# A two-layer decoder on eight cores: layer 1's queries in three parts, its VectorE and TensorE work in another order, and layer 0's scores and probability transposes side by side

## The chip, the cores and the metric

The kernel runs on the eight cores of one Trainium2 chip. Each core has a matrix engine (TensorE, PE in the views), a vector engine (VectorE, DVE), an engine for functions of one input (ScalarE, ACT), a general engine (GpSimd, POOL) and a queue that issues transfers (SyncE, SP). Each engine works through its own list in order; semaphores tie the lists together. The metric is the device time of the slowest core, in microseconds (us). The cores exchange nothing here: each computes the output of 128 tokens from its own inputs.

## The reference

A sequence of 1024 tokens of width 1024 goes through two layers. Layer 0 mixes retention heads and dilated window attention, layer 1 is a sliding window of 128 keys with grouped queries and sinks; an MLP with a squared ReLU stands behind each.

```python
for layer in range(DEPTH):
    h = rmsnorm(x, norm_mix[layer])
    if layer % 2 == 0:
        x = x + even_mixer(...)       # retention and dilated attention
    else:
        x = x + swa_mixer(...)
    h = rmsnorm(x, norm_mlp[layer])
    x = x + square(relu(h @ w_up[layer])) @ w_down[layer]

def swa_mixer(h, ...):                # layer 1: 16 query heads, 4 key heads of 64
    q, k, v = split(h @ w_qkv + b_qkv)
    q, k = rope(rmsnorm(q, q_gain)), rope(rmsnorm(k, k_gain))
    s = (q @ k.T) * 64 ** -0.5        # keys at distance 0 to 127
    m = max(rowmax(s), sink)
    p = exp(s - m)
    o = p @ v / (rowsum(p) + exp(sink - m))
    return from_heads(o) @ w_out
```

## The kernel before

Every core computes layer 0 for its own 128 tokens and the 128 before them, and layer 1 for its own. A product of float32 values is made of three products of rounded parts: `three` issues high by high, low by high and high by low. So each block of weights, a chunk of 128 x 2048 (1 MB), comes by a transfer into one of a few `raw` buffers, ScalarE rounds it (`W_hi`, line 1020) and VectorE takes the remainder (`W_lo`, line 1389), for some chunks with GpSimd. This is a split. The chunks of layer 1 from Q2 on are in the list `ALONE` and are split by VectorE without GpSimd. A `raw` buffer is free for the next transfer when the split on VectorE is done; a slot of `W_hi` and `W_lo` is free when TensorE has used it (`CHUNK_USED`). Names of chunks: Q0 to Q3 are layer 1's query weights, OB0 to OB3 its output projection, UB and DB the two sides of its MLP; `after("OB0")` is the chunk that takes OB0's slot, UB0a, and so on.

The order of every engine's work is written out by hand. Two places matter here.

In layer 0, four tiles of values (DV 4 to 7) are projected in 32 steps, each of three products. Between them stand the scores of eight pairs of units (`scores(w)`) and the transposes of their probabilities (`turn_probs(u)`, 16 units), at the steps that the table `during` names:

```python
for w in range(2, 7):
    during[6 + 4 * w] = [lambda w=w: scores(w)]
for u in range(n_units // 2):
    during[13 + 2 * u] = [lambda u=u: turn_probs(u)]
```

For each unit VectorE takes the maxima, ScalarE the exponentials, VectorE normalises, TensorE transposes, ScalarE copies the result (`probs_T`).

In layer 1, TensorE projects keys and values of two tiles (KV 7, KV 6) and then the queries in two halves of eight heads (Q 0 with the chunks Q0 and Q1, Q 1 with Q2 and Q3). VectorE adds the bias (`add_bias`), rotates (`queries1`), sums the squares that ScalarE made (`query_squares`) and asks GpSimd for the inverse root (`ask` and `power`). TensorE transposes the queries (`turn_queries1`), and then works through four groups of four heads: scores (`scores1`), maxima and exponentials on VectorE and ScalarE, transposes (`turn_probs1`), values (`values1`), division by the sum on VectorE (`normalise1`), transposes (`turn_out1`), split (`out1`, `out1_lo`). Of the output projection `project_out1(g)` does one group at a time, both halves of the columns (512 each). The sums then go into `X`, times the gain into `xn` (`add_sums`), through transposes (`norm_turn`) into the two parts of the next input (`norm_hi`, `norm_lo`), and the MLP begins (`up1(0)`). In the last MLP `up1(j)` and `down1(j-1)` alternate, with a split for each of their four chunks; `hidden_lo1(j)` makes the lower half of a hidden tile.

## Time and profile before

| | us |
|---|---|
| median of 3 runs | 619.96 |
| lowest, highest | 601.05, 622.36 |
| the profiled execution | 599.3 |
| its span on the slowest core, core 7 | 597.5 |
| spans of all cores | 592.1 to 597.5 |
| TensorE busy | 565.8 (95%) |
| VectorE busy | 400.9 (67%) |
| ScalarE busy | 317.2 (53%) |
| GpSimd busy | 189.1 (32%) |

The times of all rows are microseconds from the start of core 7's span in the profiled execution. The row of one matmul tells its start and a modelled length; matmuls overlap, so the distance of two starts says more about the pace than the length. "Idle before" is the time in which the engine stood still ahead of the row, and the name behind the arrow is what ended it.

### The profile page before, as it was taken

The page shows a single profiled execution, that of the slowest core. Times are in us where ns is not written, and L with a number is a line of the kernel's source. Part 1 is how long each engine was busy: PE and PEld are TensorE (multiplying, and loading weights), DVE is VectorE, ACT ScalarE, POOL GpSimd, SP SyncE. Part 2 cuts the span into 40 slices and gives each one's busy share as a digit, 9 for nine tenths or more (in the row PEclk, how much of TensorE's full clock was granted, in tenths as well). Part 3 has the DMA queues.
Part 4 walks back from the last instruction along what each step waited for, and adds up shares of the span by engine and source line. Part 5 has one row for each costly group of instructions (what it writes and reads, how often), then busy time and mean ns, then how long its engine had stood idle before and what let it go on. Part 6 is the DMA issues. An engine that isn't in the chain of part 4 may idle for free.

```text
span 597.5 us, 8467 instructions; the slowest of 8 cores (592.1 to 597.5 us)
## 1 busy us (share of the span) xinstructions
PE 565.8 (95%) x3392; PEld 470.9 (79%) x3392; DVE 400.9 (67%) x603; ACT 317.2 (53%) x378; POOL 189.1 (32%) x97
## 2 busy tenths in 40 slices
PE   0999999999999999999999999999999898999996
PEld 0889899888886678878888888888786676888875
DVE  6666746647875555477764446774668787989884
ACT  4694564421726555346444535644355855787771
POOL 2403895214431000004574566674612200000000
PEclk9999999999999899999999999999999999999999
DMA  8867643330141403749956546756333254999980
GB/s 243 299 210 241 233 161 142 141 124 18 26 186 72 143 2 113 276 128 322 362 207 226 190 154 236 273 194 268 144 109 138 72 213 176 321 331 344 344 312 35
DMA packets 17030, 115.42 MB, mean 193 GB/s; under 512 B 2016, under 2 KB 2272, under 8 KB 3552
## 3 DMA queue, kind: packets, MB, share of 16 engines
q1 hardware_dynamic: 15552, 108.98, 52.2%
q10 hardware_dynamic: 1440, 5.90, 2.9%
q8 instruction: 27, 0.44, 0.3%
q14 instruction: 11, 0.09, 0.0%
HBM read 114.35 MB, written 0.52 MB: 192 GB/s over the span
## 4 chain that ended last, share of the span: by engine, by line
PE 73%; DVE 8%; POOL 7%; DMA 6%; ACT 4%; issue 2%; SPq 0%; DVEq 0%; ACTq 0%
PE ps L446 17%; PE ps L448 16%; PE ps L447 16%; PE ps L815 9%; DMA raw<-w_in 5%; PE ps L814 4%; DVE W_lo L1389 3%; POOL W_lo L1959 3%; POOL st L1966 2%; PE ps L698 2%; PE ps L683 1%; PE ps L811 1%; ACT W_hi L1020 1%; PE ps L671 1%; DMA raw<-xs_in 1%
## 5 line engine op out<-in xcount | busy, mean ns | idle before, releaser
L1389 DVE TENSOR_TENSOR W_lo<-raw,W_hi 128x1280 fp32r<-128x1280 f32 (+1 forms) x95 | 194.4, 2060 | 67.5 <-ACT W_hi L1020 67.4
L1020 ACT ACTIVATE W_hi<-raw 128x2048 fp32r<-128x2048 f32 x95 | 179.4, 1911 | 58.2 <-DMA raw<-w_in 35.4
L1959 POOL TENSOR_TENSOR W_lo<-raw,W_hi 128x768 fp32r<-128x768 f32 x47 | 138.4, 2960 | 182.7 <-ACT W_hi L1020 182.7
L446 PE MATMUL ps<-W_hi,hT_hi 128*128 128x512 f32 (+1 forms) x256 | 95.3, 372 | 15.5 <-DVE hT_lo L1397 14.3
L447 PE MATMUL ps<-W_lo,hT_hi 128*128 128x512 f32 (+1 forms) x256 | 92.2, 360 | 0.0
L448 PE MATMUL ps<-W_hi,hT_lo 128*128 128x512 f32 (+1 forms) x256 | 92.2, 360 | 0.0
L815 PE MATMUL ps<-H_both,W_hi 128*128 128x512 f32 x224 | 79.9, 396 | 0.0
L446 PE MATMUL ps<-W_hi,a_hi 128*128 128x512 f32 x192 | 75.6, 394 | 3.4 <-DVE a_lo L1924 2.5
L448 PE MATMUL ps<-W_hi,a_lo 128*128 128x512 f32 x192 | 74.8, 389 | 0.0
L447 PE MATMUL ps<-W_lo,a_hi 128*128 128x512 f32 x192 | 74.8, 389 | 0.0
L446 PEld LDWEIGHTS ps<-W_hi,hT_hi 128*128 128x128 f32 x256 | 49.2, 192 | 27.3 <-issue 21.3
L1966 POOL TENSOR_TENSOR st<-st 128x8 f32<-128x8 f32 (+3 forms) x21 | 34.3, 1636 | 93.2 <-DVE st L1404 93.0
L814 PE MATMUL ps<-H_both,W_lo 128*128 128x256 f32 x224 | 62.6, 279 | 0.0
L448 PEld LDWEIGHTS ps<-W_hi,hT_lo 128*128 128x128 f32 x256 | 49.2, 192 | 7.2
L447 PEld LDWEIGHTS ps<-W_lo,hT_hi 128*128 128x128 f32 x256 | 49.3, 193 | 5.8
L815 PEld LDWEIGHTS ps<-H_both,W_hi 128*128 128x128 f32 x224 | 42.0, 188 | 8.6
L446 PEld LDWEIGHTS ps<-W_hi,a_hi 128*128 128x128 f32 x192 | 36.0, 188 | 11.8 <-DVE a_lo L1924 3.8
L814 PEld LDWEIGHTS ps<-H_both,W_lo 128*128 128x128 f32 x224 | 42.2, 189 | 1.7 <-DVE H_both L1704 0.3
L448 PEld LDWEIGHTS ps<-W_hi,a_lo 128*128 128x128 f32 x192 | 36.0, 188 | 7.7
L447 PEld LDWEIGHTS ps<-W_lo,a_hi 128*128 128x128 f32 x192 | 36.1, 188 | 7.3
L1269 ACT ACTIVATE relu<-ps 128x512 f32<-128x512 f32 x16 | 9.5, 594 | 38.6 <-PE ps L815 38.6
L1274 ACT ACTIVATE a_hi<-relu 128x512 fp32r<-128x512 f32 x16 | 10.1, 633 | 36.2 <-DVE relu L1756 36.2
(223 smaller groups left out, 886.1 us busy)
## 6 DMA issues: line engine op xcount, KB each, us to landing
raw<-w_in SPq DMA_DIRECT2D x92, 1024.0 KB, 6.7
raw<-xs_in SPq DMA_DIRECT2D x7, 1024.0 KB, 6.6
raw<-xt_in SPq DMA_DIRECT2D x3, 1024.0 KB, 8.3
nlm<-nlm_in ACTq DMA_DIRECT2D x2, 1024.0 KB, 6.1
gB<-gains_in ACTq DMA_DIRECT2D x3, 512.0 KB, 4.9
raw<-xt_in SPq DMA_DIRECT2D x2, 512.0 KB, 9.6
X<-xs_in ACTq DMA_DIRECT2D x1, 1024.0 KB, 8.1
bias<-bias_in ACTq DMA_DIRECT2D x1, 768.0 KB, 6.9
```

What stands on the lines that cost most here:

```text
L446: mm(o, a[0], b[0], start=first, stop=False)
L447: mm(o, a[0], b[1], start=False, stop=False)
L448: return mm(o, a[1], b[0], start=False, stop=last)
L698: last = mm(o[HD * e:HD * (e + 1), CQ * c0:CQ * c1], V[:, tile, HD * (2 * p + e):HD * (2 * p + e + 1)], PT0[i][:, c0:c1, e, k, CQ * p:CQ * ...
L814: mm(o[:, 0:2 * P], lo, H_hi[:, d, :], start=False, stop=False)
L815: last = mm(o, hi, H_both[:, d, :, :], start=False, stop=d == KD - 1)
L1020: A(W_hi_of[W_AT[w]], src, ACT.Copy).then_inc(w_hi, 1)
L1269: A(relu0[:, j % 2, :].rearrange("p (f n) -> p f n", f=2), ps[:, b:b + 2, 2 * P:4 * P], ACT.Copy).then_inc(u_half, 1)
L1274: A(a0_hi[:, j % 2, :, :].rearrange("p f n -> p (f n)"), relu0[:, j % 2, :], ACT.Copy).then_inc(a_hi, 1)
L1389: E.tensor_tensor(W_lo_of[s][:, c], raws[RAW_AT[RI[name]]][:, c], W_hi_of[s][:, c].bitcast(f32), ALU.subtract).then_inc(w_lo_dve, 1)
L1959: E.tensor_tensor(W_lo_of[s][:, c], raws[RAW_AT[RI[name]]][:, c], W_hi_of[s][:, c].bitcast(f32), ALU.subtract).then_inc(w_lo_pool, 1)
L1966: E.tensor_tensor(dst, dst, neghalf[:, 0:dst.shape[-1]], ALU.pow).then_inc(pow_done, 1)
```

## The change

The query heads of layer 1 are done in three parts of 4, 4 and 8 heads (`Q_PARTS`); the first two use the two halves of the columns of Q0 and Q1, so their products are 256 columns wide. The bias, the squares, the rotation, the root and the transposes follow the parts, with a place in the sum's buffer for each. The pieces of the output projection are single triples (`out_piece(k, c)`: block k, half c) and are written out one by one among the other steps. VectorE asks for the root of the third norm (`ask_rstd`) ahead of the splits and takes the answer later; the splits of Q2, Q3, OB0 to OB3 and of the first MLP chunks stand at other places in its list and in ScalarE's. The last sum is done in halves (`add_last`, `gain_last`). In the last round of the last MLP, VectorE makes the lower half of the hidden tile between two splits, and ScalarE does the upper half of one chunk ahead of the relu; the slot of each `UB?a` is free after half of its product (`uba_used`). In layer 0, scores 2 to 6 stand one step later, and the transposes of two units stand together with them. Which engine splits which chunk stays as it was.

```diff
 for w in range(2, 7):
-    during[6 + 4 * w] = [lambda w=w: scores(w)]
+    during[7 + 4 * w] = [lambda w=w: scores(w)]
 for u in range(n_units // 2):
-    during[13 + 2 * u] = [lambda u=u: turn_probs(u)]
+    at = 15 + 4 * (u // 2)
+    during[at] = during.get(at, []) + [lambda u=u: turn_probs(u)]
...
+Q_PARTS = [(0, 4), (4, 4), (8, 8)]
...
-            project1(("Q", 0), ("Q0", "Q1"), 1, True, lambda d: d == 5 and turn_keys1(1, 1))
+            project1(("Q", 0), ("Q0", "Q1"), 1, True, ks=range(0, 5), width=256)
+            turn_keys1(1, 1)
+            project1(("Q", 0), ("Q0", "Q1"), 1, True, ks=range(5, 8), width=256)
...
+            def out_piece(k, c):
+
+                g = k // 2
+                pe.wait_ge(z_max, 1)
+                pe.wait_ge(m1_ready, g + 1)
+                chunk("OB%d" % g)
+                w = 1024 * (k % 2) + 512 * c
+                last = three(ps[:, 2 + c, :], (m1_hi[:, k, :], m1_lo[:, k, :]), pair("OB%d" % g, w, w + 512), k == 0, k == KD - 1)
```

In VectorE's list for layer 1's attention:

```diff
-            both_norms(2, 1, ACC_OA + 1, (1, 0), (rn[:, 1:2], rn[:, 0:1]))
-            dve.wait_ge(n_sq, 3)
-            rsqrt(rn[:, 2:3], mn[:, 2:3], lambda: split("Q2"))
+            both_norms(2, 1, ACC_OA + 1, (1, 0), (rn[:, 1:2], rn[:, 0:1]), lambda: ask_rstd(2), lambda: split("Q2"))
+            answer()
...
-            keys1(1, 1, lambda: split("Q3"))
+            ask_rstd(3)
+            keys1(1, 1)
...
+            maxima1(0, lambda: query_scale(0, scale0))
+            split("Q3")
+            scale1 = query_squares(1)
+            maxima1(1, lambda: query_scale(1, scale1))
             split("OB0")
+            add_bias(2)
+            queries1(2)
             normalise1(0)
...
+            split(after("OB0"))
+            add_last(0)
+            gain_last(0)
             split(after("OB1"))
+            norm_lo(4, 4, H1_hi[:, :, :], H1_lo[:, :, :], 0)
+            add_last(1)
+            gain_last(1)
```

In the rounds of the last MLP, VectorE:

```diff
                 split(after("UB%da" % j))
+                if j == N1 - 1:
+                    hidden_lo1(j)
                 if j >= 1:
                     split(after("UB%db" % j))
                     split(after("DB%da" % (j - 1)))
-                    hidden_lo1(j)
+                    if j < N1 - 1:
+                        hidden_lo1(j)
```

In the same rounds, ScalarE:

```diff
+                if j == N1 - 1:
+                    split(after("UB%da" % j))
                 if j < N1:
                     act.wait_ge(u_done, n + 1)
```

Three places as the built programs have them. The first is TensorE in layer 0 around steps 12 to 15. L505 is the last transpose of the queries and keys, L683 (after the change L685) the probability transposes, L671 (L673) the scores, L446 to L448 (L448 to L450) the three products. Before:

```order
955 L505 MATMUL ps<-const,kn 128x128 x3
956 L446 MATMUL ps<-W_hi,hT_hi 128x512
957 L447 MATMUL ps<-W_lo,hT_hi 128x512
958 L448 MATMUL ps<-W_hi,hT_lo 128x512
959 L683 MATMUL ps<-const,Pm_113 128x128 [waits stack_act,p_ready]
960 L683 MATMUL ps<-const,Pm_113 128x128 x3
961 L446 MATMUL ps<-W_hi,hT_hi 128x512
962 L447 MATMUL ps<-W_lo,hT_hi 128x512
963 L448 MATMUL ps<-W_hi,hT_lo 128x512
964 L671 MATMUL ps<-kT_109,qT_110 32x128 [waits s_max]
```

After:

```order
962 L448 MATMUL ps<-W_hi,hT_hi 128x512
963 L449 MATMUL ps<-W_lo,hT_hi 128x512
964 L450 MATMUL ps<-W_hi,hT_lo 128x512
965 L673 MATMUL ps<-kT_109,qT_110 32x128 [waits s_max]
966 L673 MATMUL ps<-kT_109,qT_110 32x128 x7
967 L673 MATMUL ps<-kT_109,qT_110 32x384 x8
968 L685 MATMUL ps<-const,Pm_113 128x128 [waits stack_act,p_ready]
969 L685 MATMUL ps<-const,Pm_113 128x128 x3
970 L685 MATMUL ps<-const,Pm_114 128x128 [waits p_ready]
971 L685 MATMUL ps<-const,Pm_114 128x128 x3
972 L448 MATMUL ps<-W_hi,hT_hi 128x512
```

The first probability transposes moved from behind step 12 to behind step 14 and the scores, and the second set stands right behind the first.

The second place is VectorE in layer 1 from the last operation on the first part of the queries to the first maxima (L1850, after the change L1909). L1812 (L1868) sums the squares, L1389 is a split, L1830 adds the bias of the next part. Before:

```order
403 L1808 TENSOR_TENSOR Gq<-ropeA,ropeB 128x8x16 [waits l1_sq,dve_step]
404 L1812 TENSOR_REDUCE st<-sqq 128x8
405 L1404 TENSOR_SCALAR st<-st 128x8 [waits dve_step]
406 L1389 TENSOR_TENSOR W_lo<-raw_73,W_hi 128x2048 [waits w_hi]
407 L1850 ISA Z_119,st<-ps,swm 128x256 [waits z_done,swm_full]
```

After:

```order
403 L1861 TENSOR_TENSOR Gq<-ropeA,ropeB 128x4x16 [waits l1_sq,dve_step]
404 L1868 TENSOR_REDUCE st<-sqq 128x4 [waits l1_sq]
405 L1437 TENSOR_SCALAR st<-st 128x4 [waits sq_read]
406 L1830 SCALAR_TENSOR_TENSOR Gq<-ps,st,bias 128x256 [waits gemm_done]
407 L1856 TENSOR_TENSOR ropeA<-Gq,qtab 128x64 [waits b_added]
408 L1857 TENSOR_TENSOR ropeB<-Gq,qtab 128x4x8
409 L1858 TENSOR_TENSOR ropeB<-Gq,qtab 128x4x8
410 L1861 TENSOR_TENSOR Gq<-ropeA,ropeB 128x4x16 [waits l1_sq,dve_step]
411 L1909 ISA Z_119,st<-ps,swm 128x256 [waits z_done,swm_full]
```

The split of OB0 is gone from between the query's squares and the first maxima, and the bias and the rotation of the second part, of 256 columns, stand there.

The third place is VectorE from the last piece of layer 1's attention (L1880, after the change L1939) to the splits ahead of the MLP's first square. L1693 (L1720) is a sum into X, L1699 (L1726) the gain, L1704 (L1749) the lower half of the norm, L1389 (L1422) a split. Before:

```order
479 L1880 TENSOR_TENSOR m_lo<-ps,m_hi 128x256 [waits m1_hi_done]
480 L1389 TENSOR_TENSOR W_lo<-raw_74,W_hi 128x2048 [waits w_hi]
481 L1693 TENSOR_TENSOR X<-ps,X 128x512 [waits acc_done,g_full]
482 L1699 TENSOR_TENSOR xn<-X,gB 128x512 [waits x_added]
483 L1704 TENSOR_TENSOR H_lo<-ps,H_hi 128x512 [waits nT_hi]
484 L1693 TENSOR_TENSOR X<-ps,X 128x512 [waits acc_done]
485 L1699 TENSOR_TENSOR xn<-X,gB 128x512 [waits x_added]
486 L1704 TENSOR_TENSOR H_lo<-ps,H_hi 128x512 [waits nT_hi]
487 L1389 TENSOR_TENSOR W_lo<-raw_73,W_hi 128x2048 [waits w_hi] x2
```

After:

```order
487 L1939 TENSOR_TENSOR m_lo<-ps,m_hi 128x256 [waits m1_hi_done]
488 L1422 TENSOR_TENSOR W_lo<-raw_74,W_hi 128x2048 [waits w_hi]
489 L1720 TENSOR_TENSOR X<-ps,X 128x512 [waits acc_done]
490 L1726 TENSOR_TENSOR xn<-X,gB 128x512 [waits x_added,g_full]
491 L1422 TENSOR_TENSOR W_lo<-raw_74,W_hi 128x2048 [waits w_hi]
492 L1749 TENSOR_TENSOR H_lo<-ps,H_hi 128x512 [waits nT_hi]
493 L1720 TENSOR_TENSOR X<-ps,X 128x512 [waits acc_done]
494 L1726 TENSOR_TENSOR xn<-X,gB 128x512 [waits x_added,g_full]
495 L1749 TENSOR_TENSOR H_lo<-ps,H_hi 128x512 [waits nT_hi]
496 L1422 TENSOR_TENSOR W_lo<-raw_73,W_hi 128x2048 [waits w_hi] x2
```

Where one split stood ahead of the first sum there are now two, UB0a's ahead of it and UB0b's behind its gain, ahead of the lower half that the MLP's first product takes.

## Rows read from the trace of the kernel before

**Rows 1.** The page, part 1: engine, busy us, share of the span, instructions.
```profile
PE 565.8 (95%) x3392; PEld 470.9 (79%) x3392; DVE 400.9 (67%) x603; ACT 317.2 (53%) x378; POOL 189.1 (32%) x97
```

**Rows 2.** The view by core: span and mean granted clock.
```profile
core 2: 596.5 us, clock 1.000
...
core 7: 597.5 us, clock 0.997
```

**Rows 3.** TensorE's waits: who waited for whom, us in total, times, longest.
```profile
PE ps L446 <- DVE a_lo L1924: 2.5, 3, 1.6
PE ps L683 <- ACT kT L1065: 1.8, 1, 1.8
PE ps L858 <- DVE k1n L1840: 1.3, 1, 1.3
PE ps L851 <- DVE Gq L1808: 1.1, 1, 1.1
PE ps L888 <- ACT PT L1328: 1.0, 1, 1.0
PE ps L908 <- DVE o1n L1874: 1.0, 3, 0.5
PE ps L758 <- DVE xn L1699: 0.9, 1, 0.9
...
PE ps L446 <- DVE H_lo L1704: 0.7, 1, 0.7
...
PE ps L888 <- ACT Z L1319: 0.4, 1, 0.4
```

**Rows 4.** Busy time by engine, clock, DMA share, GB/s; DMA issues; 500 to 580.
```profile
500.00:580.00 80.00, 79.46 (x364) 64.92 (x362) 69.36 (x45) 59.34 (x44) 0.00 (x0) 1.00 0.92 313
...
raw<-w_in SPq DMA_DIRECT2D x24, 1024.0 KB, 11.7
```

**Rows 5.** TensorE in order of time, layer 0: start, us, instruction, idle before.
```profile
194.77 0.87 PE L683 MATMUL ps<-const,Pm 128*128 128x128 f32 x4 [1.81 <-ACT kT L1065]
...
198.61 0.50 PE L446 MATMUL ps<-W_hi,hT_hi 128*128 128x512 f32 x1
...
199.77 0.48 PE L446 MATMUL ps<-W_hi,hT_hi 128*128 128x512 f32 x1
```

**Rows 6.** TensorE in order of time, where 256 columns give way to 512.
```profile
61.68 0.28 PE L448 MATMUL ps<-W_hi,hT_lo 128*128 128x256 f32 x1
61.80 0.40 PE L446 MATMUL ps<-W_hi,hT_hi 128*128 128x512 f32 x1
62.03 0.40 PE L447 MATMUL ps<-W_lo,hT_hi 128*128 128x512 f32 x1
```

**Rows 7.** Busy time by engine, granted clock, DMA; two stretches of layer 0.
```profile
192.00:200.00 8.00, 6.18 (x53) 3.70 (x52) 6.35 (x17) 3.53 (x8) 0.00 (x0) 0.79 0.34 122
...
219.30:228.40 9.10, 9.10 (x172) 7.89 (x171) 5.78 (x18) 6.82 (x17) 0.00 (x0) 1.00 0.01 2
```

**Rows 8.** VectorE in order of time, where layer 1's attention begins.
```profile
444.10 0.69 DVE L1704 TENSOR_TENSOR H_both<-ps,H_both 128x512 fp32r<-128x512 f32 x1 [2.67 <-ACT H_both L1250]
...
448.31 0.48 DVE L1783 SCALAR_TENSOR_TENSOR Gk<-ps,st,bias 128x256 f32<-128x256 f32 x1 [0.67 <-POOL st L1966]
...
450.57 2.28 DVE L1389 TENSOR_TENSOR W_lo<-raw,W_hi 128x2048 fp32r<-128x2048 f32 x1
```

**Rows 9.** TensorE in order of time, layer 1's attention.
```profile
461.67 1.14 PE L876 MATMUL ps<-kT,qT 64*128 64x256 f32 x8
...
481.99 1.03 PE L888 MATMUL ps<-const,Z 128*128 128x128 f32 x8
482.86 1.90 PE L901 MATMUL ps<-V,PT 128*128 128x65 f32 x16
...
498.74 0.50 PE L446 MATMUL ps<-W_hi,H_hi 128*128 128x512 f32 x1 [0.72 <-DVE H_lo L1704]
```

**Rows 10.** GpSimd in order of time: the root for the first half of the queries.
```profile
461.04 3.61 POOL L1966 TENSOR_TENSOR st<-st 128x8 f32<-128x8 f32 x1 [4.11 <-DVE st L1404]
```

More of the change, by code:

```diff
@@ L836, in _, with project1 @@
                      lambda: pe.wait_ge(a_lo, j + 2), both_turns(2, (1, 0)))
-            def project1(key, names, i, first, ready=lambda d: None, ks=range(KD)):
-                return project(key, names, 512, lambda d: 512 * d,
+            def project1(key, names, i, first, ready=lambda d: None, ks=range(KD), width=512, at=0):
+                return project(key, names, width, lambda d: 512 * d + at,
                                lambda d: (H_hi[:, d, P * i:P * (i + 1)], H_lo[:, d, P * i:P * (i + 1)]), ks, first, ready)
@@ L848, in turn_queries1 @@
             def turn_queries1(i):
+                h0, nh = Q_PARTS[i]
                 pe.wait_ge(q1_ready, i + 1)
-                for c in range(4):
-                    last = nc.tensor.transpose(ps[:, 6 + i, P * c:P * (c + 1)],
-                                               Gq[:, 512 * i + P * c:512 * i + P * (c + 1)], ident)
+                if i == 2:
+                    pe.wait_ge(t1_copied, 4)
+                for c in range(nh // 2):
+                    last = nc.tensor.transpose(ps[:, (6, 7, 7)[i], P * c:P * (c + 1)],
+                                               Gq[:, HD * h0 + P * c:HD * h0 + P * (c + 1)], ident)
                 last.then_inc(t1_done, 1)
@@ L962, in up1 @@
+            out_piece(6, 1)
+            out_piece(7, 1)
+            for d in range(0, 2):
+                up_step(0, d)
+            norm_turn(4, 1, 4, 1)
+            for d in range(2, 8):
+                up_step(0, d)
             def up1(j, middle=None):
@@ L1245, in mean_square_x, with norm_hi @@
                   accum_out=mn[:, n:n + 1]).then_inc(n_sq, 1)
-            def norm_hi(n, bank, dst):
-                for c in range(2):
+            def norm_hi(n, bank, dst, halves=(0, 1)):
+                for c in halves:
                     act.wait_ge(nT_done, 2 * n + c + 1)
@@ L1301, in copy_keys1 @@
                 A(kT1[:, :, P * i:P * (i + 1)], ps[:, 4 + i, :].rearrange("p (h n) -> p h n", h=KVH), ACT.Copy).then_inc(t1_copied, 1)
-            squares1(kb_added, 1, sqk[:, 1, :], Gk[:, 1, :])
-            squares1(kb_added, 2, sqk[:, 0, :], Gk[:, 0, :])
-            split("OB0")
-            copy_keys1(1, 1)
-            split("OB1")
-            squares1(b_added, 3, sqq[:, :], Gq[:, 0:512])
-            copy_keys1(0, 2)
-            copy_queries1(0)
-            split("OB2")
             def probs1(g):
@@ L1332, in out1 @@
                 A(m1_hi[:, 2 * g:2 * g + 2, :], ps[:, 6 + g % 2, 0:256].rearrange("p (j n) -> p j n", j=2), ACT.Copy).then_inc(m1_hi_done, 1)
+            squares1(kb_added, 1, sqk[:, 1, :], Gk[:, 1, :])
+            squares1(kb_added, 2, sqk[:, 0, :], Gk[:, 0, :])
+            copy_keys1(1, 1)
+            split("OB0")
+            query_squares1(0)
+            copy_keys1(0, 2)
+            copy_queries1(0)
+            query_squares1(1)
+            copy_queries1(1)
             probs1(0)
-            copy_queries1(1)
+            split("OB1")
             probs_T1(0)
             probs1(1)
+            query_squares1(2)
+            probs_T1(1)
+            copy_queries1(2)
+            out1(0)
+            split("OB2")
             probs1(2)
-            probs_T1(1)
-            out1(0)
+            out1(1)
+            probs_T1(2)
             probs1(3)
-            probs_T1(2)
             split("OB3")
-            out1(1)
             probs_T1(3)
+            out1(2)
             split(after("OB0"))
-            out1(2)
+            out1(3)
             split(after("OB1"))
-            out1(3)
-            act.wait_ge(zv_done, KVH)
+            norm_hi(4, 4, H1_hi[:, :, :], (0,))
             split(after("OB2"))
-            norm_hi(4, 4, H1_hi[:, :, :])
+            norm_hi(4, 4, H1_hi[:, :, :], (1,))
             split(after("OB3"))
@@ L1369, in _ @@
                     A(relu1[:, j % 2, :], ps[:, 2 + j % 2, :], ACT.Relu).then_inc(u_read, 1)
-                    split(after("UB%da" % j))
+                    if j < N1 - 1:
+                        split(after("UB%da" % j))
                     if j >= 1:
@@ L1705, in norm_lo, with both_norms @@
                                 ALU.subtract).then_inc(nT_lo, 1)
-            def both_norms(n0, m, done, tiles, scales=(None, None)):
+            def both_norms(n0, m, done, tiles, scales=(None, None), summed=lambda: None, meanwhile=lambda: None):
                 def low(h):
@@ L1910, in _ @@
             out1_lo(2)
-            split(after("OB0"))
             normalise1(3)
             out1_lo(3)
+            split(after("OB0"))
+            add_last(0)
+            gain_last(0)
             split(after("OB1"))
-            add_sums(4, 1, 2, ACC_OB - 1, norm=2, between=lambda c: c == 1 and norm_lo(4, 4, H1_hi[:, :, :], H1_lo[:, :, :], 0))
+            norm_lo(4, 4, H1_hi[:, :, :], H1_lo[:, :, :], 0)
+            add_last(1)
+            gain_last(1)
             norm_lo(4, 4, H1_hi[:, :, :], H1_lo[:, :, :], 1)
```

210 lines of the change are left out of this document (119 added, 91 removed), and 2 rows, old and new, of the table CHUNK_USED.

## The prediction

> **What bounds the kernel now.** I read the page first: TensorE is busy for 95% of the span [rows 1], so a change of order can only win TensorE's waits, time at a low clock, or its own extra instructions. The view by core gives the scale: each core runs on its own, the slowest is core 7 with 597.5 us, and core 2 stands 1.0 below it [rows 2]; the execution took 599.3, so 1.8 us lie around the span. The view of waits then says where TensorE stands still [rows 3]: 1.8 once in layer 0 (the probability transposes, line 683), 6.4 in layer 1's attention (lines 858, 851, 888 twice, 908, 758 and the first up product of layer 1's MLP), and 2.5 in the last MLP, of which one wait is 1.6. The first load's 14.3 us and the other waits are out of the change's reach. Up to the last MLP TensorE sets the pace, and a wait taken away moves all that follows. In the last MLP it shares that with the weights: from 500 to 580 the DMA engines are 0.92 busy with 24 loads of 1 MB [rows 4], so there a gain lasts only if the loads start earlier too.
>
> **Layer 0.** While DV tiles 4 to 7 are projected (32 steps of three products), the first probability transpose stands at step 13 and waits 1.81 us for a copy on ScalarE, which is late because it stands behind the exponentials [rows 5]. In the new order steps 13 and 14 (six products of 0.23 us, a pitch that the two kinds of rows in [rows 6] show: 0.12 for 256 columns, 0.23 for 512) and scores(2) go first, so TensorE comes to that transpose some 2.4 us later, when the copy is long done. Scores(2) itself asks for the maxima of units 0 and 1, and the trace puts the transpose's wait down to the copy alone, not to them. The wait goes whole: 1.8 us on every core. On core 7 the wait was followed by a stretch at half clock: the window from 192 to 200 shows a granted clock of 0.79, a mean of the two levels [rows 5, 7]. From the transpose at 194.77 to the triple at 199.77 there are 5.0 us; at the full clock I count 0.35+0.35 for two sets of transposes, 1.4 for six products, 1.0 for the scores and some 0.5 of changes between them, 3.3 to 3.4. So core 7 can win 1.6 more. Core 2 has no such stretch (its mean clock is 1.000), so it can't.
>
> The clustering by itself I cost at almost nothing. A change between the two kinds of product costs about 0.1 us (the first product after transposes lasts 0.48, after scores 0.50, within a stream 0.40: [rows 5]); 13 places become 5, but eight transposes in a row also lose the cover of the stream that one set of four has. I take 0.2 of gain, between -0.3 and +0.8. VectorE's and ScalarE's chain for a pair of units has the whole distance between two clusters (twelve products at 0.23 and two microseconds of small ones, 4.8 us), as it has now. Layer 0 in sum: 2.0 us on a core with a steady clock, 3.6 on core 7.
>
> Here a rule stands against the change. The trace shows that small products and transposes alone, packed for nine microseconds (219.3 to 228.4), leave the granted clock at 1.00 [rows 7]. The Trainium skill (TensorE: Matmul & The Clock Gate, Part 4: PE-mode transpose) says that transposes don't count as activity for the clock in the same way. By that rule the new clusters would lower the clock; by the row they don't. It comes back as a rival.
>
> **Layer 1, up to the first scores.** Today VectorE asks for the second norm's root after both lower halves of the transposed input, and then splits Q2 (2.28 us) before it takes the answer; the key bias starts at 448.31. Then Q3's split of 2.28 us stands inside the first key chain [rows 8]. The change asks right after the sums, some 5 us earlier, does Q2's split in the hole before the last lower half, and moves Q3's split behind the first maxima. The key bias then starts at about 445.0, right after the last lower half, which is at 444.10 now (and comes 0.2 later, because Q3's upper half now stands on ScalarE before that copy); the first keys are ready some 5 us earlier, the second are tied to the end of their product and come about 4.5 earlier. The 1.3 us wait for keys goes. Query part 0 has half the columns, which saves some 0.6 us of bias, squares and rotation. So the first scores start near 456.6 in place of 461.67 [rows 9]. GpSimd's root for them may take the 3.61 us that the first query root takes now [rows 10]: asked for at 455.6 it is there at 459.2 and is wanted only after the maxima, at 459.4.
>
> The parts cost TensorE little: 48 products of 256 columns at 0.12 for 24 of 512 at 0.23 are 5.8 for 5.5, **0.3 us more**, and five more changes of kind are some 0.5.
>
> **Layer 1, from the third part on.** Here a new wait is made. VectorE's queue now holds Q3's split behind maxima 0 and OB0's behind maxima 1; behind OB0's stand the bias and the rotation of the third query part (eight heads). Its product ends at about 468.3, the rotated queries come at 470.1, and TensorE, which comes at 469.1, waits about 1.1, and then 0.4 for the first normalised output. Scores(2) starts at about 471.3, where it starts at 469.32 now. So of 5 us won at the start 2 are lost. From there on I lay the pieces of the output projection between the chains: 16 triples at 0.7 (11.0), two sets of eight transposes (2.0), three sets of values (5.6), two of scores (2.2) [rows 9], the small transposes and changes (some 1.7), 22.5 us in all. They cover the waits of lines 888 and 908. Two waits stay: UB0a's split stands ahead of the first sum (0.4), and UB0b's split of 2.28 stands ahead of the lower half of the norm, for which TensorE's first up product waits 1.0. The walk puts that product at 471.3 + 22.5 + 1.4 = 495.2 in place of 498.74 [rows 9], 3.5 earlier. A count by waits is lower: 6.4 now, 1.1 + 0.4 + 0.4 + 0.4 + 1.0 = 3.3 later (one 0.4 is the wait for the first exponentials), less 0.3 of extra work: 2.8. I take **3.0**. Bounds: all of the 6.4 less 0.3 plus what the walk has too much, some 6; and, if VectorE's chains come 2.28 later at one more place, 0.7.
>
> **The last MLP.** UB1a's split, which frees the buffer from which the 24 loads follow one another, comes right after the lower half of the norm in both orders, so the stream moves with the products and keeps the gain. UB2b's load comes some 4 us nearer to it than now (its buffer is freed by the delayed split of UB0b), into a gap of the DMA engines; I cost it at nothing, and at one load (3 us, 80 us for 24 with gaps) if the gap is gone. At the very end VectorE does DB7a's and DB7b's splits (2.28 each, as those of [rows 8]) and then the lower half of the last hidden tile; TensorE waits 1.6 for it [rows 3]. With the hidden tile between the two splits, it starts 2.2 earlier on six products that need DB7a alone (1.4 us) and then stands for DB7b at about the time at which it begins now. ScalarE now does DB7a's upper half before the relu, and waits there for that load; VectorE is in DB6b's split meanwhile, which covers it. I take **1.3**, between 0 and 1.5.
>
> **Sum.** Core 2: 596.5 - 2.0 - 3.0 - 1.3 = 590.2. Core 7: 597.5 - 3.6 - 3.0 - 1.3 = 589.6. A half-clock stretch that falls on another core by chance costs 1.6, as on core 7 now. So 590.2 + 1.8 = 592.0, which is 0.988 of 599.3. The median of the runs shown is 619.96, the lowest 601.05: the profiled execution lies 3.3% below that median. I carry the share over: 0.988 x 619.96 = **612.5**. One of three runs shown stood at the level of the profiled execution, and there the same share gives 592 to 594.
>
> **Rivals.**
> Loads take it back. If the stream of [rows 4] doesn't start earlier, because the split of UB1a comes late or UB2b's load joins its queue, the 3.0 of layer 1 is lost and the rest stays: 595.1, or 615.6. For it: TensorE waits for weights on core 7 already. Against: the buffers are freed by splits that move with the products. Chance 0.12.
> VectorE becomes the bound, **slower**. Seven splits of 2.28 us (Q3, OB0, OB1 with OB2, OB3, UB0a, UB0b) now stand ahead of something that TensorE waits for. If all came onto the path, 16.0 would take the place of the waits of 6.4; with 0.8 of extra work and the gains of layer 0 and of the end (3.3) that is +7.1, 606.4, or 627. It decides from the point where more than about four of the seven are bare. Against: by the walk TensorE has products of its own to do beside all but the last. Chance 0.08.
> The clock falls. If each of the four clusters brings a half-clock stretch of the price above (1.6), 6.4 are lost and layer 0 and 1 together give little: 598.4, or 619. The row of 219.3 to 228.4 speaks against it; the page on TensorE cited above for it. Chance 0.07.
> The layer-0 wait only moves to step 15, because the copy comes later still. Then 594, or 614. Chance 0.08.
> My forecast has 0.65.
>
> **How the numbers follow.** Two per cent, 12.0 us of 599.3, is about what a measurement of this kernel can tell from no change. No bound of the terms reaches it (3.6 + 6 + 1.5 = 11.1), so faster gets 0.1, for what the walk may have missed; slower by over 2% needs the VectorE rival and more, 0.05; within 2% 0.85. The range goes from 590, where the larger terms meet the level of the profiled execution (599.3 - 9.5), to 618, the loads rival with the clock's price beside it on the scale of the median; the VectorE rival lies out.
>
> **What would show it.** Right: no wait at the first probability transposes; first scores about 5 us after layer 1's key product; a wait of about 1 us before the third part's transposes and another at the first up product; that product 5 us earlier than now on core 2's clock; last wait of 1.6 gone, a short one for DB7b in its place. Wrong: the first up product earlier but the end not (loads); waits of 2 us at several splits (VectorE); granted clock under 1 in layer 0 on most cores.

## The result and the profile after

The changed kernel takes 0.9859 of the time of the kernel before, with a 95% interval of 0.9837 to 0.9880. Three of its four runs took 591.7 to 592.2 us, the profiled execution among them 592.16. The forecast was 0.988, which is 592.0 on the scale of the profiled execution. Two of the three runs shown ahead of the prediction and one of the changed kernel's four (665.9) had been slowed on part of the chip and are left out of the comparison, so 612.5, the same share of the median shown then, is 3.5% above the median of the other three now (591.96). The gain lies within the 2% that the chances speak of, and its interval is clear of no change.

Page, part 1, and the view by core:

```profile
PE 563.6 (95%) x3416; PEld 472.6 (80%) x3416; DVE 402.2 (68%) x611; ACT 317.0 (54%) x380; POOL 184.8 (31%) x98
```

```profile
core 2: 589.3 us, clock 1.000
...
core 4: 590.1 us, clock 1.000
...
core 7: 590.1 us, clock 1.000
```

TensorE's share of the span is what it was [rows 1]. Core 2 is 7.2 shorter and core 7 is 7.4 shorter [rows 2]. To see where, I cut the work of every core at three places that both kernels have. **A** goes from the first scores between DV's steps to the first transpose for layer 0's MLP. **B** goes from the first transpose for layer 1's input to the first up product of layer 1's MLP. **C** goes from there to the end of the last product. On core 7 these are the following rows (the last product ends at 586.49 + 0.39):

```profile
185.97 1.09 PE L673 MATMUL ps<-kT,qT 64*32 64x128 f32 x32
...
249.54 0.60 PE L761 MATMUL ps<-const,xn 128*128 128x128 f32 x4
...
430.43 0.60 PE L761 MATMUL ps<-const,xn 128*128 128x128 f32 x4
...
492.10 0.50 PE L448 MATMUL ps<-W_hi,H_hi 128*128 128x512 f32 x1 [0.76 <-DVE H_lo L1749]
...
586.49 0.39 PE L450 MATMUL ps<-W_hi,a_lo 128*128 128x512 f32 x1
```

A and B agree between the eight cores within 0.1 us, where no low clock falls into them, so they resolve tenths that a time of the whole kernel can't. C spreads by 0.4 to 4.2 between the cores of an execution; in it TensorE also waits behind transfers that come late. The medians of the eight cores are below. The mean of cores is over runs: three of the changed kernel, and 17 of the kernel before that ran beside the first nine experiments:

| kernel | A | B | C | mean of cores |
|---|---|---|---|---|
| before | 65.91 | 65.51 | 95.30 | 595.46 |
| after | 63.58 | 61.67 | 94.50 | 588.45 |
| difference | -2.33 | -3.84 | -0.80 | -7.01 |

The three differences add up to 6.97. That the mean of cores gives nearly the same is in part chance: it also holds the time ahead of A, which differs by 0.4 in the medians, and it compares runs of different times and chips. In the last two experiments, where both kernels ran side by side, it fell by 8.0 (597.89 to 589.90). Layer 0's MLP between A and B takes 180.9 in both. C alone does not resolve 0.8: four kernels with the last MLP of before gave 94.39 to 95.58, the changed one 94.50 and 95.15 on two chips. What happens there is read from the waits.

TensorE's waits on core 7, whole execution, beside [rows 3]:

```profile
PE ps L448 <- DVE hT_lo L1430: 14.3, 1, 14.3
...
PE ps L1007 <- DVE act L1998: 1.2, 1, 1.2
PE ps L857 <- DVE Gq L1861: 1.1, 1, 1.1
...
PE ps L448 <- DVE H_lo L1749: 0.8, 1, 0.8
PE ps L448 <- DVE a_lo L1987: 0.5, 1, 0.5
...
PE ps L761 <- DVE xn L1726: 0.4, 1, 0.4
...
PE ps L448 <- DVE W_lo L1422: 0.2, 1, 0.2
...
PE ps L876 <- ACT qT L1326: 0.2, 1, 0.2
```

The 1.8 at layer 0's probability transposes is gone, and so are the 1.3 for the keys and the waits of lines 888 and 908. Layer 1's attention is left with 1.09 for the third part's queries, 0.16 for their copy, 0.41 and 0.76 at the end: 2.4 in place of 6.4. The last MLP lost its 1.6, but has a wait that was not there, 1.2 for a square (L1998: VectorE multiplies the result of the relu by itself).

TensorE in layer 0, where [rows 5] has the wait:

```profile
195.36 1.09 PE L673 MATMUL ps<-kT,qT 64*32 64x128 f32 x32
196.38 1.09 PE L685 MATMUL ps<-const,Pm 128*128 128x128 f32 x8
197.23 0.47 PE L448 MATMUL ps<-W_hi,hT_hi 128*128 128x512 f32 x1
```

Two windows of layer 0, columns as in [rows 7]; the granted clock is the third number from the end:

```profile
196.00:204.00 8.00, 8.00 (x69) 5.65 (x54) 6.16 (x18) 5.30 (x12) 0.00 (x0) 1.00 0.59 190
204.00:220.00 16.00, 16.00 (x241) 11.44 (x240) 8.07 (x26) 8.79 (x21) 0.00 (x0) 1.00 0.10 38
```

No idle time stands ahead of the eight transposes, and the clock is full around the clusters.

TensorE in layer 1, starts that answer to [rows 9]:

```profile
453.73 1.14 PE L876 MATMUL ps<-kT,qT 64*128 64x256 f32 x8
...
467.06 0.66 PE L857 MATMUL ps<-const,Gq 128*128 128x128 f32 x4 [1.09 <-DVE Gq L1861]
...
468.40 1.14 PE L876 MATMUL ps<-kT,qT 64*128 64x256 f32 x8 [0.16 <-ACT qT L1326]
```

Counted from B's start, the first scores come at 23.3 (before: 28.4), those of the third group at 38.0 (before: 36.1). The first up product comes at 61.7 (before: 65.5).

VectorE around the third part:

```profile
461.88 2.28 DVE L1422 TENSOR_TENSOR W_lo<-raw,W_hi 128x2048 fp32r<-128x2048 f32 x1
465.13 0.75 DVE L1830 SCALAR_TENSOR_TENSOR Gq<-ps,st,bias 128x512 f32<-128x512 f32 x1 [0.97 <-PE ps L450]
```

OB0's split is over 0.97 before the bias can begin, because the product is not there yet. So the split is covered. Bias and rotation then last 1.87 (465.13 to 467.00), and the wait of 1.1 is the part of them that TensorE has no work of its own for.

ScalarE and VectorE at the end, core 7:

```profile
574.33 1.92 ACT L1040 ACTIVATE W_hi<-raw 128x2048 fp32r<-128x2048 f32 x1 [1.81 <-DMA raw<-w_in]
576.14 0.58 ACT L1401 ACTIVATE relu<-ps 128x512 f32<-128x512 f32 x1
```

```profile
573.15 2.28 DVE L1422 TENSOR_TENSOR W_lo<-raw,W_hi 128x2048 fp32r<-128x2048 f32 x1
576.75 0.69 DVE L1998 TENSOR_TENSOR act<-relu 128x512 f32<-128x512 f32 x1 [1.32 <-ACT relu L1401]
```

ScalarE stands 1.81 for DB7a's load with the relu behind it. VectorE's split of DB6b ends 1.32 before the relu does, and TensorE waits 1.20 for the square. The largest such wait on cores 0 to 7 is 0, 0.21, 0, 0, 1.08, 0.32, 0.12 and 1.20; in the kernel before it is 0 on all.

### The profile page after: what moved, and what is told of

It is laid out like the page before. It is cut to its first block, busy times and chain, and to the rows that moved or that the text cites. A ratio compares the mean times of both kernels' runs of the same rounds, so it can differ in the third digit from the quotient of the medians.

```text
span 590.1 us, 8558 instructions; the slowest of 8 cores (586.7 to 590.1 us)
## 1 busy us (share of the span) xinstructions
PE 563.6 (95%) x3416; PEld 472.6 (80%) x3416; DVE 402.2 (68%) x611; ACT 317.0 (54%) x380; POOL 184.8 (31%) x98
## 4 chain that ended last, share of the span: by engine, by line
PE 75%; DMA 8%; DVE 7%; POOL 5%; ACT 3%; issue 2%; SPq 1%; ACTq 0%; DVEq 0%
PE ps L448 17%; PE ps L450 16%; PE ps L449 16%; PE ps L818 9%; DMA raw<-w_in 6%; PE ps L817 4%; DVE W_lo L1422 3%; POOL W_lo L2025 2%; PE ps L700 2%; PE ps L673 1%; PE ps L685 1%; PE ps L814 1%; DMA raw<-xs_in 1%; PE ps L898 1%; PE ps L507 1%
## 5 line engine op out<-in xcount | busy, mean ns | idle before, releaser
L1422 DVE TENSOR_TENSOR W_lo<-raw,W_hi 128x1280 fp32r<-128x1280 f32 (+1 forms) x95 | 196.1, 2078 | 68.1 <-ACT W_hi L1040 67.9
L448 PE MATMUL ps<-W_hi,hT_hi 128*128 128x512 f32 (+1 forms) x256 | 94.4, 369 | 16.2 <-DVE hT_lo L1430 14.3
L450 PE MATMUL ps<-W_hi,hT_lo 128*128 128x512 f32 (+1 forms) x256 | 92.1, 360 | 0.0
L448 PE MATMUL ps<-W_hi,a_hi 128*128 128x512 f32 x192 | 75.5, 393 | 1.7 <-DVE a_lo L1805 0.9
L450 PE MATMUL ps<-W_hi,a_lo 128*128 128x512 f32 x192 | 74.8, 389 | 0.0
L448 PEld LDWEIGHTS ps<-W_hi,hT_hi 128*128 128x128 f32 x256 | 49.3, 193 | 25.2 <-issue 18.8
L2032 POOL TENSOR_TENSOR st<-st 128x8 f32<-128x8 f32 (+3 forms) x22 | 30.7, 1401 | 101.3 <-DVE st L1437 101.2
L450 PEld LDWEIGHTS ps<-W_hi,hT_lo 128*128 128x128 f32 x256 | 49.3, 193 | 7.2
L448 PEld LDWEIGHTS ps<-W_hi,a_hi 128*128 128x128 f32 x192 | 36.0, 188 | 9.7 <-issue 1.3
L450 PEld LDWEIGHTS ps<-W_hi,a_lo 128*128 128x128 f32 x192 | 36.0, 188 | 7.6
L449 PEld LDWEIGHTS ps<-W_lo,a_hi 128*128 128x128 f32 x192 | 36.1, 188 | 7.3
```

Of the source, the lines that this page charges most:

```text
L448: mm(o, a[0], b[0], start=first, stop=False)
L449: mm(o, a[0], b[1], start=False, stop=False)
L450: return mm(o, a[1], b[0], start=False, stop=last)
L1422: E.tensor_tensor(W_lo_of[s][:, c], raws[RAW_AT[RI[name]]][:, c], W_hi_of[s][:, c].bitcast(f32), ALU.subtract).then_inc(w_lo_dve, 1)
L2032: E.tensor_tensor(dst, dst, neghalf[:, 0:dst.shape[-1]], ALU.pow).then_inc(pow_done, 1)
```

## The experiments

Each has the medians of A, B and C of its profile, and a ratio to the kernel before with its interval where it was timed. The first four ran together on one chip, so did the next four, and the last two; the second form of the third part's product ran by itself.

**Layer 0 alone.** The kernel before with the two edits of `during` shown in the change.

> The kernel before with the new table of layer 0 alone: scores 2 to 6 one step later, probability transposes in pairs. Stretch A (first scores between DV's steps to the first transpose for layer 0's MLP) takes 65.9 us on seven cores of the kernel before and 63.58 on all of the changed one. My theory, the wait of 1.8 plus what the clusters save in changes between kinds of product: A 63.6 on every core, stretches B (layer 1's attention, 65.5) and C (last MLP, 95.3) as before, time 0.996 of the kernel before. Rival, layer 0 gains only because something in layer 1 or in the transfers changed too: A stays above 64.5.

A 63.57, B 65.51, C 94.39; ratio 0.9948 (0.9924 to 0.9972). The table of layer 0 does all of A by itself and touches B not at all.

**Layer 0 without pairs.**

```diff
+    during[7 + 4 * w] = [lambda w=w: scores(w)]
...
+    at = 15 + 2 * u
+    during[at] = during.get(at, []) + [lambda u=u: turn_probs(u)]
```

> As the run before, but the probability transposes stand two steps later one unit at a time, every second step, without the pairs: scores first at step 15, no clusters of eight. If the wait for the copy is all that matters, A is 63.6 here too. If the clusters bring what my forecast put at 0.2 (bounds -0.3 and +0.8) and the first trace at 0.5, A is 64.1 here: 65.9 less 1.8. If the wait came back in another place for want of pairs, A is 65 or more.

A 63.69, within 0.02 on all cores; 0.9962 (0.9945 to 0.9978). It is near the first number of the expectation, but not for its reason: the later place gives 2.22, 0.4 more than the wait of 1.8. Every second transpose now stands right behind scores, so 13 places with a change of kind become 9, which would fit the 0.1 per change of the forecast. To pair the transposes takes four places more away and gives only 0.12: by the starts of TensorE's rows the twelve products of a pair take 2.93 for 3.04, but eight transposes in a row take 0.85 where two sets of four take 0.76.

**The early asking alone**, in the kernel before:

```diff
-            both_norms(2, 1, ACC_OA + 1, (1, 0), (rn[:, 1:2], rn[:, 0:1]))
-            dve.wait_ge(n_sq, 3)
-            rsqrt(rn[:, 2:3], mn[:, 2:3], lambda: split("Q2"))
+            both_norms(2, 1, ACC_OA + 1, (1, 0), (rn[:, 1:2], rn[:, 0:1]), lambda: ask_rstd(2), lambda: split("Q2"))
+            answer()
...
-            dve.wait_ge(n_sq, 4)
-            rsqrt(rn[:, 3:4], mn[:, 3:4])
             add_bias_keys(GI[("KV", 7)], 1)
+            ask_rstd(3)
             keys1(1, 1, lambda: split("Q3"))
```

> The kernel before with only the early asking of layer 1 on VectorE: the third norm's root is asked for right after the sums, Q2's split stands before the last lower half, the fourth root is asked for after the first key bias. Queries stay in two halves, Q3's split stays in the first key chain. Stretch B (first transpose for layer 1's input to the first up product of its MLP) is 65.5 before and 61.7 in the changed kernel. Theory: the asking removes the 1.3 us wait for the keys and little else, B about 64.2; the other 2.5 come from the three parts and from the single pieces of the output projection laid between the chains. Rival: the early root is the whole gain, and the parts and pieces only spend it: B 62.5 or less. Third possibility, Q3's split takes its place: B 65.3.

B 63.47, so 2.04 of the 3.84; 0.9951 (0.9932 to 0.9970). It lies between theory (64.2) and rival (62.5 or less). TensorE's waits in B, where those for keys are no longer in the list:

```profile
PE ps L888 <- ACT PT L1328: 1.0, 1, 1.0
PE ps L908 <- DVE o1n L1879: 1.0, 3, 0.5
PE ps L758 <- DVE xn L1699: 0.9, 1, 0.9
PE ps L851 <- DVE Gq L1813: 0.9, 1, 0.9
PE ps L446 <- DVE H_lo L1704: 0.7, 1, 0.7
PE ps L888 <- ACT Z L1319: 0.4, 1, 0.4
```

Set against the kernel before step by step, 1.44 is won up to the first keys, 0.33 at the second keys and 0.2 at the queries (1.1 became 0.9). The three parts, the single pieces and the places of the splits give the other 1.8. That part is a difference of two kernels and was not run by itself.

**ScalarE's last round in the old order**, in the changed kernel:

```diff
-                if j == N1 - 1:
-                    split(after("UB%da" % j))
...
-                    if j < N1 - 1:
-                        split(after("UB%da" % j))
+                    split(after("UB%da" % j))
```

> The changed kernel with ScalarE's last round in the old order, relu of the last hidden tile ahead of DB7a's upper half; VectorE's part of the reorder stays. In the changed kernel the last hidden tile's transposes wait 1.2 us on core 7 and 1.1 on core 4, 0.2 and 0.3 on cores 1 and 5, for a square that waits for a relu that stands behind DB7a's load. Theory, this order made that wait: it is gone on all cores, DB7a's and DB7b's splits end as before, stretch C (first up product of the last MLP to the last product) falls from 94.8 to 93.6 on core 7 and by 0.3 to 0.5 in the median of cores. Rival, DB7a's load is late anyway and the wait only moves behind it: the wait is gone, a longer one for DB7a or DB7b follows, C unchanged.

The wait for the square is 0 on all eight cores, C is 93.92 in the median and 93.75 on core 7; 0.9863 (0.9841 to 0.9886). TensorE's last waits, on its slowest core:

```profile
PE ps L448 <- DVE W_lo L1419: 0.5, 1, 0.5
PE ps L448 <- DVE a_lo L1984: 0.4, 1, 0.4
```

So ScalarE's half of the reorder made the wait for the square, 0.37 in the mean of the cores. Undoing it does not win all of that: the wait for DB7b's lower half was 0.2 on six cores and is now 0.5 on six, 0.2 more in the mean. What is left, some 0.2, neither the ratio nor C (94.50 to 93.92) can resolve; the waits can.

**The whole last round in the old order**, in the changed kernel: the edit above, and `hidden_lo1(7)` on VectorE again behind DB7a's split and DB7b's.

> The changed kernel with the last round of the last MLP wholly in the old order, on VectorE (both splits ahead of the last hidden tile's lower half) and on ScalarE (relu first). Theory of the forecast, the reorder on VectorE is worth 1.3: the wait of 1.6 some 5.7 us before the last product comes back on every core in place of 0.2 to 0.5 some 4.4 us before it, and stretch C is 1.3 longer than with ScalarE's part alone undone (93.9), 95.2 in the median of cores. Rival, the end is set by DB7b's load and split and the reorder moves a wait without shortening anything: C stays at 93.9, and the distance from the end of the last split to the last product stays at 4.4.

The wait of 1.6 is back on every core, 5.7 us before the end, and C is 95.50, 1.58 more than with VectorE's reorder, but on another chip, and C alone does not resolve that; 0.9882 (0.9865 to 0.9899). By the waits it is 1.6 for 0.2 to 0.55, so 1.05 to 1.4. The rival falls: from the end of the last split to the last product 6.4 pass again, for 4.4. The earlier release of the slots of `UB?a` stays in this run, and with a C of 95.50 for 95.30 no gain of its own can be seen.

```profile
PE ps L448 <- DVE a_lo L1984: 2.4, 2, 1.6
```

**OB0's split behind the third part.**

```diff
-            split("OB0")
             add_bias(2)
             queries1(2)
+            split("OB0")
```

> The changed kernel with OB0's split moved behind the bias and the rotation of the third query part. If that split makes the wait of 1.1 us ahead of the third part's transposes, the wait goes and stretch B falls from 61.7 to about 60.6. If, as the trace after shows, VectorE stands idle 0.97 behind the split until the product ends, the wait stays at 1.1 and the split is bare in its new place: the first normalised output, which stands right behind it, comes 2.3 later, TensorE waits some 2 us at the transposes of it, and B is 63.5 to 64. That would also be the price of one split that has lost its cover, which the slower rival counted at 2.28.

The wait of 1.09 stays, and 2.29 come behind it. But B is 66.8 to 68.3, 5.1 to 6.7 more than in the changed kernel, not 2.

```profile
466.66 0.66 PE L857 MATMUL ps<-const,Gq 128*128 128x128 f32 x4 [1.09 <-DVE Gq L1861]
469.61 0.48 PE L905 MATMUL ps<-const,o1n 128*128 128x128 f32 x2 [2.29 <-DVE o1n L1933]
470.02 2.09 PE L876 MATMUL ps<-kT,qT 64*128 64x256 f32 x8
472.03 3.67 PE L898 MATMUL ps<-V,PT 128*128 128x65 f32 x16
```

```profile
469.00:480.00 11.00, 10.39 (x41) 7.72 (x42) 5.34 (x25) 4.59 (x8) 1.64 (x1) 0.54 0.28 98
```

After the second wait the scores last 2.09 for 1.14, and the granted clock is 0.54 in the mean of 11 us: the level of 1.2 GHz, for 6.83 us on four cores and 10.24 on the other four. One split that loses its cover here costs 2.3 for itself and 2.8 to 4.4 for the clock. A single wait of this length does not always bring it: of nine other waits of 2.0 to 2.8 us in the profiles, behind the first load's, three had a half-clock stretch behind them (one of 2.04, 2.29 and 2.81 each) and six had none (2.05 to 2.62). Whether it takes both waits here, or the small products behind them, was not run.

**Two splits shared with GpSimd**, in the changed kernel:

```diff
-ALONE = [...] + W_NAMES[WI["Q2"]:]
+ALONE = [...] + [n for n in W_NAMES[WI["Q2"]:] if n not in ("UB0a", "UB0b")]
...
             power(rh1[:, 16:24])
+            split("UB0a", "UB0b")
```

> The changed kernel with the splits of UB0a and UB0b shared with GpSimd, as those of layer 0's MLP are (1280 columns for VectorE, 768 for GpSimd). A whole split takes VectorE 2.28 us, a shared one 1.86 in the mean of the trace, 1.43 by its columns. If the two waits at the start of the last MLP (0.41 for the last sum's first half, 0.76 for the norm's lower half) come from these two splits on VectorE, both shrink by 0.4 to 0.8 and B is 60.5 to 60.9. If they come from TensorE's own results and ScalarE's copy, B stays at 61.7. If GpSimd, 2.9 us for each, comes too late with UB0b, a wait for its lower half appears in the first up product.

B 62.31, which is 0.64 worse; neither side of the expectation. VectorE's parts are shorter (1.5), but the multiplication between them, 0.69 in the changed kernel, lasts 2.26. The multiplication for the other half of the sum, with GpSimd idle, takes 0.69 in this run too. First VectorE, then GpSimd:

```profile
488.09 2.26 DVE L1726 TENSOR_TENSOR xn<-X,gB 128x512 f32<-128x512 f32 x1
490.28 1.48 DVE L1422 TENSOR_TENSOR W_lo<-raw,W_hi 128x1280 fp32r<-128x1280 f32 x1
...
493.28 0.69 DVE L1726 TENSOR_TENSOR xn<-X,gB 128x512 f32<-128x512 f32 x1
```

```profile
487.99 1.81 POOL L2025 TENSOR_TENSOR W_lo<-raw,W_hi 128x768 fp32r<-128x768 f32 x1 [2.55 <-ACT W_hi L1040]
```

The multiplication begins 0.1 after GpSimd's part and ends 0.55 after GpSimd's end (489.80), so it hardly ran in between. TensorE waits 1.79 for it, in place of 0.41; the wait of 0.76 for the norm's lower half is gone. The Trainium skill (SBUF — State Buffer, Who interferes with whom) says that a VectorE instruction with two inputs in SBUF and a GpSimd instruction that reads there block each other, and that whichever starts second stands until the first is done. The trace agrees with it: 2.26 for 0.69.

**The third part's product earlier, first form.** The edits of the two runs above that concern ScalarE's last round and the sharing, and:

```diff
-            project1(("Q", 2), ("Q2", "Q3"), 1, True, ks=range(4, 7))
+            project1(("Q", 2), ("Q2", "Q3"), 1, True, ks=range(4, 8))
             values1(0)
-            project1(("Q", 2), ("Q2", "Q3"), 1, True, ks=range(7, 8))
             turn_probs1(1)
```

on VectorE OB0's split behind `query_squares(2)`, and `out_piece(0, 1)` ahead of `turn_probs1(2)`.

> The changed kernel with four edits that the runs so far point to: relu first in ScalarE's last round; UB0a and UB0b shared with GpSimd; the last step of the third query part ahead of the first group's values (TensorE then has 2.5 us of values and transposes to do while VectorE adds the bias and rotates) with OB0's split behind them; one piece of the output projection ahead of the third group's probability transposes. Theory, each takes its own wait: 1.1 for the third part's queries, 0.4 to 1.2 at the start of the last MLP, 0.6 in C; B 59.5 to 60.3, C 93.9, time 0.997 of the changed kernel, 0.983 of the kernel before. Rival, VectorE's chain for the third group's maxima comes 1 us later behind the moved split and TensorE waits for it at the transposes of its probabilities: B 61 or more.

B 62.31, C 94.48; 0.9873 (0.9849 to 0.9897). B is over the 61 of the rival, but not for the rival's reason. The wait for the third part's queries is gone, but their copy on ScalarE is waited for in its place, 0.9, because ScalarE copies probabilities first. Another 0.4 comes for the second group's. The sharing's 1.8 is there again.

```profile
PE ps L761 <- DVE xn L1722: 1.8, 1, 1.8
PE ps L876 <- ACT qT L1325: 0.9, 1, 0.9
PE ps L898 <- ACT PT L1345: 0.4, 1, 0.4
```

**Second form.** Without the sharing, with VectorE's order as in the changed kernel and no piece moved; on ScalarE, beside relu first:

```diff
-            probs_T1(1)
             copy_queries1(2)
+            probs_T1(1)
```

> The changed kernel with three edits: relu first in ScalarE's last round; the last step of the third query part ahead of the first group's values on TensorE, with VectorE's order as in the changed kernel; ScalarE copies the third part's transposed queries ahead of the second group's transposed probabilities. In the changed kernel VectorE stands idle 0.97 ahead of the third part's bias; the product now ends 1.9 earlier, so the bias starts right behind OB0's split, some 0.9 earlier, and TensorE has 2.6 us of its own work to do until the rotated queries are there. Theory: the wait of 1.09 ahead of those transposes goes and nothing of the size comes back, stretch B falls from 61.7 to 60.6 to 61.0, and C is 93.9: together 1.3 us of 591, 0.998 of the changed kernel, 0.984 of the kernel before. Rival: the next chains (first normalised output, the second group's values) are late by as much, B stays at 61.7, as in the run that moved OB0's split too, and what remains is ScalarE's edit at the end.

B 60.76, 0.91 less than in the changed kernel and inside the theory's 60.6 to 61.0, with 0.8, 0.4 and 0.2 left of the waits; C 94.25; 0.9866 (0.9805 to 0.9927), an interval too wide to say more. Two further runs put the changed kernel and this one side by side.

> The changed kernel itself, on the chip and beside the runs of the kernel before that the next run has too, so that the two can be told apart. In the first runs its cores took 588.45 in the mean and its slowest core 590.1. Expected: 0.986 to 0.988 of the kernel before, mean of cores 588 to 589, few cores or none at a mean clock of 0.998 or below (the kernel before: 43 of 136).

A 63.57, B 61.65, C 95.15; 0.9872 (0.9849 to 0.9896). The mean of cores is 589.90, over the 588 to 589 expected; the kernel before takes longer on this chip too. At a mean clock of 0.998 or below are 4 of its 48 cores, of the kernel before 34 of 72.

> The kernel with the third query part's product ended early and relu first, again, in more rounds and beside the changed kernel. Theory, its shorter stretch B (60.76 for 61.67) and ScalarE's edit at the end both reach the time: mean of cores 1.3 to 1.5 below that of the changed kernel, the time 0.998 of it. Rival, the end is set by the stream of loads, whose last transfers don't move with TensorE: the mean of cores and the time are as those of the changed kernel within 0.5.

A 63.57, B 60.75, C 95.16; 0.9844 (0.9818 to 0.9870), mean of cores 588.80. The mean of cores is 1.1 lower and the mean time 1.5 (593.0 for 594.5). The intervals of the ratios overlap, but the means of single runs scatter by 0.4 to 0.5 only, and C is the same, so B's 0.9 was not lost behind it. ScalarE's edit does not show in C here: the wait for the square (up to 0.70) is gone, and TensorE's other waits in C, most of them behind late loads, grow by as much (those for the hidden tile's lower half from 1.4 to 1.7 in the mean of cores). Theory holds for B, the rival for the last MLP.

## Why the prediction came out as it did

**Layer 0, forecast 2.0, measured 2.33.** The wait went whole. Its cause was named rightly: with the transposes later, nothing waits for the copy. The clustering's 0.2 was 0.5, inside its bounds, and it came mostly (0.4) from the transposes that stand behind scores, little (0.12) from the pairs.

**The clock term, 1.6 on core 7.** In this execution it came: A was 67.44 on core 7, 1.53 over the other cores, and that went with the wait. The parts that the forecast lists for the full clock add up to 3.6, not to its 3.3 to 3.4, which would make the term 1.4; the other cores take 3.44 from the first transpose to the same product. But it failed as a term of one place: the stretch does not belong to this place. The kernel with the asking alone has the wait of 1.82 on all eight cores, and none has a half-clock stretch behind it; with the eight cores of before that is one in sixteen. What the forecast left out is that TensorE's waits in other places are followed by such stretches too. On core 3 of the kernel before, one of 3.41 begins right behind the wait of 0.72 ahead of the first up product:

```profile
490.00:500.00 10.00, 8.38 (x33) 6.17 (x31) 5.00 (x7) 3.63 (x4) 0.00 (x0) 0.83 0.65 220
```

Over all runs of the kernel before that are compared here, 77 of 208 cores show a mean clock of 0.998 or less, so one stretch at least; of the changed kernel 4 of 72. At 1.6 each this is (0.37 - 0.06) x 1.6 = 0.5 us in the mean of cores, which the medians of A, B and C don't hold. What it gives the slowest core is not settled: on the first chips the mean of the slowest cores fell by 8.0 (598.1 to 590.1) where the mean of all fell by 7.0, on the last chip by 7.7 where that fell by 8.0.

**Layer 1, forecast 3.0, measured 3.84.** The walk (3.5) was nearer than the count by waits (2.8), and the count failed by its waits: 3.3 were forecast and 2.4 came. The walk held: from B's start it puts the first scores at 23.3, those of the third group at 38.0 with 1.1 of wait ahead, and the first up product at 61.9; they came at 23.3, 38.0 and 61.7. The 0.4 for the first normalised output did not come, nor the one for the first exponentials, and UB0b's was 0.8 for 1.0. The early asking is worth 2.04 by itself. The words that put OB0's split ahead of the bias as what makes the wait are wrong: VectorE was idle behind it, and moving the split left the wait as it was. The 3.61 for GpSimd's root did not come either: its first query root takes 1.01 now, for half as many heads. Before, it began while VectorE's split of OB0 ran (460.86 to 463.14), and it ended 1.5 after that split, nearly as long as the same root takes later by itself (1.64). VectorE and GpSimd before, then GpSimd in the changed kernel:

```profile
460.86 2.28 DVE L1389 TENSOR_TENSOR W_lo<-raw,W_hi 128x2048 fp32r<-128x2048 f32 x1
468.04 1.64 POOL L1966 TENSOR_TENSOR st<-st 128x8 f32<-128x8 f32 x1 [3.40 <-DVE st L1404]
```

```profile
452.90 1.01 POOL L2032 TENSOR_TENSOR st<-st 128x4 f32<-128x4 f32 x1 [3.30 <-DVE st L1437]
```

**The last MLP, forecast 1.3, measured 0.8 by C and 1.0 by the waits** (1.6 to 0.2, less 0.37, the mean of the eight waits for the square). The step that missed is the cover given for ScalarE's part ("VectorE is in DB6b's split meanwhile, which covers it"). It did cover it on three cores; on three more 0.1 to 0.3 shows, and on cores 4 and 7 DB7a came late enough for 1.1 and 1.2. VectorE's part alone is worth 1.05 to 1.4 by the waits, about as forecast; ScalarE's takes part of it back.

**The sum.** 2.0 + 3.0 + 1.3 = 6.3 was forecast for core 2, and 7.2 came there: 2.3 in A, 3.8 in B and 1.15 in C. Core 7 came to 590.1 for 589.6: it won 3.9, 3.8 and 0.7, and lost 1.1 ahead of A, which the change doesn't touch (0.7 of it is a longer wait for ScalarE at 34 us). So that 592.0 was forecast and 592.16 came is luck in part: terms that were 0.9 too small on core 2 met a slowest core that had lost 1.1 before the first change. The ratio of 0.9859 is 0.002 below the forecast of 0.988.

**The rivals.** The loads did not take layer 1's gain back in the changed kernel: the DMA engines are 0.95 busy from 495 to 575 (before 0.92, [rows 4]), and C did not grow. They stand close, as the last two runs show. VectorE became the bound at no split: of the seven no more than 0.4 and 0.8 is left in TensorE's waits; the run with OB0's split bare shows that the rival priced one such place too low, at 2.28 where 5.1 to 6.7 came. The clock did not fall with the clusters: by the row of 196 to 220 it is 1.00. That goes with the row of 219.3 to 228.4 [rows 7]. The Trainium skill (TensorE: Matmul & The Clock Gate, Part 4: PE-mode transpose) says that transposes don't count as busy time for the clock in the same way. The prediction drew a falling clock from it as a rival; with clusters of 0.85 us between streams of products the trace shows none. The wait in layer 0 moved nowhere.

## What to carry to other kernels

Cut a trace at events that every version has, and compare the stretches core by core: that resolved tenths of a microsecond where the kernel's time resolved two or three. A wait belongs to what ends last behind it: before moving the work ahead of a late instruction, look whether its engine stands idle between the two. And an instruction that waits for a load should not stand ahead of one whose result the busiest engine wants next, unless the load is in hand on every core.

## What the runs showed of the hardware

Behind two waits of TensorE close together, 1.09 and 2.29 with 0.7 us of work between them, all eight cores went to half clock for 6.83 or 10.24 us; behind the wait of 1.09 alone no core of the changed kernel's profile did, and behind nine single waits of 2.0 to 2.8 three did. And a VectorE multiplication of 0.69 took 2.26 while GpSimd worked on its own data, so that an idle engine's help cost more than it gave.
